# Two elementwise steps and a weight split go from VectorE to GpSimd in a state-space mixer, and the conv branch's SiLU moves ahead of the head loop

**Profiler page.** How to read it: one execution, slowest core, us unless ns; L and a number is a source line. 1 busy time by engine, 2 the same in 40 slices (tenths; PEclk the granted TensorE clock), 3 DMA queues, 4 the chain that set the end, 5 groups by cost and what they waited for, 6 DMA issues and landing times.

```text
span 2701.7 us, 40817 instructions
## 1 busy us (share of the span) xinstructions
PE 2270.4 (84%) x15160; PEld 1922.2 (71%) x15160; DVE 1719.8 (64%) x2672; ACT 1079.0 (40%) x1526; POOL 669.1 (25%) x481
## 2 busy tenths in 40 slices
PE   5998887788488767785999997667999699899997
PEld 2774555677376566675869995225999599887997
DVE  3388564477458555665547667997666766645665
ACT  3221543476432635674444332001433333445433
POOL 2320001688442016882420000872000000000000
PEclk8995898899788888997999998778999899999999
DMA  5248702699426037993405451001545254432442
GB/s 235 88 186 322 261 33 77 248 344 342 155 94 265 1 114 264 322 325 142 172 24 210 181 192 63 0 0 49 193 186 200 81 187 186 156 141 94 156 186 94
DMA packets 93047, 443.72 MB, mean 164 GB/s; under 512 B 9088, under 2 KB 25600, under 8 KB 56704
## 3 DMA queue, kind: packets, MB, share of 16 engines
q1 hardware_dynamic: 79104, 390.10, 39.6%
q0 software_dynamic: 8496, 31.99, 3.1%
q10 hardware_dynamic: 5328, 20.04, 1.8%
HBM read 401.20 MB, written 40.89 MB: 164 GB/s over the span
## 4 chain that ended last, share of the span: by engine, by line
PE 39%; DVE 6%; POOLq 2%; ACT 2%; POOL 2%; DVEq 2%; issue 1%; DMA 0%; ACTq 0%
PE bank L621 12%; PE bank L620 12%; PE bank L622 11%; DVE ring_halves L380 2%; ACT high L1224 1%; POOLq L570 1%; POOLq L575 1%; PE bank L1074 1%; POOL XT L568 1%; PE bank L1051 1%; DVEq L2282 1%; PE bank L1064 1%; POOL XT L571 1%; PE bank L1137 1%; PE bank L662 0%
## 5 line engine op out<-in xcount | busy, mean ns | idle before, releaser
L620 PE MATMUL bank<-ssdb_halves,high 128*128 128x256 f32 (+1 forms) x2080 | 611.6, 294 | 62.8 <-DVE HT_halves L1655 35.2
L621 PE MATMUL bank<-HT_halves,high 128*128 128x256 f32 (+1 forms) x2096 | 622.1, 297 | 0.0
L622 PE MATMUL bank<-ssdb_halves,ring_halves 128*128 128x256 f32 (+1 forms) x2080 | 610.6, 294 | 0.0
L380 DVE TENSOR_TENSOR ring_halves<-ring,high 128x2048 fp32r<-128x2048 f32 (+1 forms) x208 | 432.9, 2082 | 163.6 <-ACT high L1224 163.0
L380 POOL TENSOR_TENSOR ring_halves<-ring,high 128x1024 fp32r<-128x1024 f32 (+1 forms) x88 | 326.7, 3714 | 684.2 <-ACT high L1224 684.2
L1224 ACT CAST high<-ring 128x2048 fp32r<-128x2048 f32 x230 | 437.6, 1905 | 129.5 <-PE bank L622 129.5
L620 PEld LDWEIGHTS bank<-ssdb_halves,high 128*128 128x128 f32 x2080 | 396.5, 191 | 82.6 <-issue 57.0
L621 PEld LDWEIGHTS bank<-HT_halves,high 128*128 128x128 f32 x2096 | 397.7, 190 | 9.1
L622 PEld LDWEIGHTS bank<-ssdb_halves,ring_halves 128*128 128x128 f32 x2080 | 392.9, 189 | 9.7
L389 DVE TENSOR_TENSOR dring_halves<-dring,dhigh 128x1024 fp32r<-128x1024 f32 (+1 forms) x152 | 225.9, 1486 | 154.4 <-ACT dhigh L1230 148.1
L1230 ACT CAST dhigh<-dring 128x1024 fp32r<-128x1024 f32 x152 | 160.7, 1057 | 237.7 <-PE bank L622 237.7
(11 more groups left out here) (425 smaller groups left out, 4326.0 us busy)
## 6 DMA issues: line engine op xcount, KB each, us to landing
ring<-in_ffn SPq DMA_DIRECT2D x88, 1024.0 KB, 5.5
ring<-in_moe SPq DMA_DIRECT2D x64, 1024.0 KB, 7.3
ring<-in_ada SPq DMA_DIRECT2D x48, 1024.0 KB, 6.1
dring<-in_ffn_down SPq DMA_DIRECT2D x88, 512.0 KB, 3.5
dring<-in_moe_down SPq DMA_DIRECT2D x64, 512.0 KB, 4.6
ring<-in_foxin SPq DMA_DIRECT2D x24, 1024.0 KB, 4.9
ring<-in_win SPq DMA_DIRECT2D x22, 1024.0 KB, 4.8
zs_b<-x_slots POOLq DMA_DIRECT2D x32, 512.0 KB, 8.5
```

The lines of the kernel that those rows point to most:

```text
L380: eng.tensor_tensor(low, w, h, ALU.subtract).then_inc(sem(f"low_{engine}"), 1)
L620: mm(o, a[0], b[0], start=first, stop=last and bool(kw), **kw)
L621: mm(o, a[0], b[1], start=False, stop=last and bool(kw), **kw)
L622: return mm(o, a[1], b[0], start=False, stop=last, **kw)
```

**Starting point.**

- median of 3 runs: 2703.91 us (2703.38 to 2708.72)
- the profiled execution's own time: 2703.38 us
- its span in the trace: 2701.7 us
- TensorE (PE) busy: 2270.4 us, 84%
- VectorE (DVE) busy: 1719.8 us, 64%
- ScalarE (ACT) busy: 1079.0 us, 40%
- GpSimd (POOL) busy: 669.1 us, 25%
- mean granted TensorE clock: 0.907 of full speed

**Task.**

```python
def conformer_conv(u, gate, p, rows):      # conv branch: 512 channels
    v = u * jax.nn.sigmoid(gate)
    ...
    return jax.nn.silu(layer_norm(y + p["conv_b"], p["conv_ln_g"], p["conv_ln_b"]))

def mixer_output(u, gate, z, xs, bm, cm, dt, a, h0_f, h0_b, p, rows):
    conv_out = conformer_conv(u, gate, p, rows)
    y_f = ssd_chunked(xs, dt[:, :, 0], a[0], bm, cm, h0_f)     # 8 heads, 2 chunks of 128
    y_b = flip_seq(ssd_chunked(...))                           # the same from the end
    y = y_f + y_b + p["d_skip"][:, None] * xs
    ssd_out = rms_norm(y.reshape(b, l, D_SSD) * jax.nn.silu(z), p["ssd_norm_g"])
    return jnp.concatenate([conv_out, ssd_out], axis=-1) @ p["w_out"]

# in ssd_chunked, per head: the part of y that comes from the state ahead of the chunk
y_off = jnp.einsum("bclhn,bchpn,bclh->bclhp", cc, h_prev, jnp.exp(a_cum))
```

**Change tried.** All low halves of the `wout` tiles are made by GpSimd instead of VectorE. GpSimd also takes the multiplication of `off_f` and `off_b` by C for each head of stream 0, in both layers, and in layer 0 the multiplication of the centred conv branch by its reciprocal deviation (`ln_scale`); the reciprocal itself (`ln_rstd`) stays on VectorE and moves from behind the head loop of stream 1 to behind its second head. The SiLU of the conv branch leaves `mixer_norms` for `ssd` of stream 0: its very start in layer 0, and just ahead of the head loop in layer 1. In `mixer_norms` ScalarE rounds chunks 0 to 3 before the root of the SSD branch, and VectorE makes their low halves before its reciprocal.

```diff
@@ -134,7 +134,7 @@
 LONE = {"win": len(W_IN_ORDER), "rt": 0, "foxf": 0}
 HALF_D = D // TCOLS
 RAW = ("ada", "poolw")
-LOW_POOL = ("win",)
+LOW_POOL = ("win", "wout")
 LOW_BOTH = ("rt", "moe", "over")
 
 
@@ -488,13 +488,36 @@
 
         @block.gpsimd
         def _(pool):
-            def tiles(name, before=None):
+            def tiles(name, before=None, late=None):
 
                 n = dict((a, b) for a, b, _ in PLAN)[name]
                 for a in range(n):
                     if before is not None and a == 0:
                         before()
+                    if late is not None and a == n - 2:
+                        late()
                     make_low(pool, "pool", SPLIT_AT[name] + a + 2)
+
+            def during_ssd(l):
+                if l < DEPTH - 1:
+                    ln_scale(l)
+                c_decayed(l)
+
+            def ln_scale(l):
+
+                y = MIX[:, 0:4, :]
+                pool.wait_ge(*at("ln_rstd", l))
+                nc.gpsimd.tensor_tensor(y, y, rstd[:].unsqueeze(1).to_broadcast([P, 4, 2 * T]), ALU.mult)\
+                    .then_inc(*done("ln_scaled", l))
+
+            def c_decayed(l):
+
+                for h in range(HEADS):
+                    p, g = h % 2, h // 4
+                    pool.wait_ge(*at("decayed", (l, 0, h)))
+                    nc.gpsimd.tensor_tensor(off_f[:, p, :], off_f[:, p, :], HT[:, 6 + g, 0:T], ALU.mult)
+                    nc.gpsimd.tensor_tensor(off_b[:, p, :], off_b[:, p, :], HT[:, 6 + g, 0:T], ALU.mult)\
+                        .then_inc(*done("c_decayed", (l, h)))
 
             def scatter(l, blocks):
 
@@ -584,7 +607,8 @@
             make_low(pool, "pool", 0)
             make_low(pool, "pool", 1)
             for l in range(DEPTH):
-                tiles(("win", l), lambda: clear_wide(l, at("mean_square", ("mix", l))))
+                tiles(("win", l), lambda: clear_wide(l, at("mean_square", ("mix", l))),
+                      lambda: during_ssd(l))
                 tiles(("wout", l))
                 tiles(("rt", l))
                 moe(l, 2 * TB if l == 0 else TB)
@@ -1329,6 +1353,9 @@
                            scale=v(f"ln_g{l}")[:, c:c + 1])
 
             def ssd(l, s, full):
+                last = l == DEPTH - 1
+                if s == 0 and not last:
+                    ln_silu(l, 2 * T)
                 for b in range(TB):
                     act.wait_ge(*at("x_tok", (l, s, b)))
                     nc.scalar.copy(xtok[:, b, :], ps[6 + b][:]).then_inc(*done("x_tok_sb", (l, s, b)))
@@ -1350,6 +1377,8 @@
                     act_fn(rms[:, tok], ps[5][:, tok], ACT.Sqrt, bias=k("eps5")).then_inc(*done("ln_root", l))
                 if not full:
                     return
+                if s == 0 and last:
+                    ln_silu(l, T)
                 act.wait_ge(*at("acum_sb", (l, s)))
                 for h in range(HEADS):
                     p = h % 2
@@ -1373,11 +1402,10 @@
             def mixer_norms(l, tok):
                 act.wait_ge(*at("y_done", l))
                 act_fn(sq[:, 4:8, tok], MIX[:, 4:8, tok], ACT.Square).then_inc(*done("ssd_sq", l))
-                ln_silu(l, tok.stop)
-                act.wait_ge(*at("mean4", ("ssd_ms", l)))
-                act_fn(rms[:, tok], ps[6][:, tok], ACT.Sqrt, bias=k("eps6")).then_inc(*done("ssd_root", l))
-                act.drain()
                 for c in range(KC):
+                    if c == 4:
+                        act.wait_ge(*at("mean4", ("ssd_ms", l)))
+                        act_fn(rms[:, tok], ps[6][:, tok], ACT.Sqrt, bias=k("eps6")).then_inc(*done("ssd_root", l))
                     if c >= 4:
                         act.wait_ge(*at("ssd_out", (l, c - 4)))
                     nc.scalar.copy(r(HT_r[:, c, tok]), MIX[:, c, tok]).then_inc(*done("mix_high", (l, c)))
@@ -1797,12 +1825,6 @@
                 dve.wait_ge(*at("mean4", ("ln_mean", l)))
                 tt(y, y, ps[4][:, 0:n].unsqueeze(1).to_broadcast([P, 4, n]), ALU.subtract).then_inc(*done("centred", l))
 
-            def ln_scale(l, n):
-
-                dve.drain()
-                y = MIX[:, 0:4, 0:n]
-                tt(y, y, rstd[:, 0:n].unsqueeze(1).to_broadcast([P, 4, n]), ALU.mult).then_inc(*done("ln_scaled", l))
-
             def ln_rstd(l, n):
                 dve.wait_ge(*at("ln_root", l))
                 nc.vector.reciprocal(rstd[:, 0:n], rms[:, 0:n]).then_inc(*done("ln_rstd", l))
@@ -1831,7 +1853,9 @@
                     i.then_inc(*done("xw", l))
                     if not full:
                         ln_rstd(l, T)
-                        ln_scale(l, T)
+                        dve.drain()
+                        y = MIX[:, 0:4, 0:T]
+                        tt(y, y, rstd[:, 0:T].unsqueeze(1).to_broadcast([P, 4, T]), ALU.mult).then_inc(*done("ln_scaled", l))
                 else:
                     tss(nacum[:], ps[7][:, 0:32].rearrange("p (a b) -> p a b", a=2), -1.0, ALU.mult)\
                         .then_inc(*done("acum_sb", (l, s)))
@@ -1861,21 +1885,16 @@
                     dve.drain()
                     tt(mix0[:, p, 0:P], mix0[:, p, 0:P], part0[:, p, :], ALU.add)
                     tt(mix1[:, p, P:T], mix1[:, p, P:T], part1[:, p, :], ALU.add).then_inc(*done("mix_sb", (l, s, h)))
-                    if s == 0:
-                        tt(off_f[:, p, :], off_f[:, p, :], HT[:, 6 + g, 0:T], ALU.mult)
-                        tt(off_b[:, p, :], off_b[:, p, :], HT[:, 6 + g, 0:T], ALU.mult).then_inc(*done("c_decayed", (l, h)))
+                    if s == 1 and h == 1:
+                        ln_rstd(l, 2 * T)
                     if h >= 3 and h % 2:
                         take((h - 3) // 2)
                 take(3).then_inc(*done("y_stream", (l, s)))
-                if s == 1:
-                    ln_rstd(l, 2 * T)
-                    ln_scale(l, 2 * T)
 
             def mixer_norms(l, tok):
                 n = tok.stop
                 dve.drain()
                 dve.drain().then_inc(*done("y_done", l))
-                make_low(dve, "dve", SPLIT_AT["wout", l])
 
                 def lows(chunks):
 
@@ -1883,15 +1902,15 @@
                         dve.wait_ge(*at("mix_high", (l, c)))
                         tt(r(MIX_r[:, c, tok]), MIX[:, c, tok], HT_r[:, c, tok], ALU.subtract).then_inc(*done("mixed", (l, c)))
 
+                lows(range(4))
                 dve.wait_ge(*at("ssd_root", l))
+                dve.drain()
                 nc.vector.reciprocal(rstd[:, 0:n], rms[:, 0:n])
-                lows(range(4))
                 dve.drain()
                 for c in range(4):
                     y = MIX[:, 4 + c, tok]
                     stt(y, y, v(f"ssd_g{l}")[:, c:c + 1], rstd[:, 0:n], ALU.mult, ALU.mult).then_inc(*done("ssd_out", (l, c)))
                 lows(range(4, KC))
-                make_low(dve, "dve", SPLIT_AT["wout", l] + 1)
 
             def residual(name, taken, gates=None, streams=1, then=None):
 
```

**Effect.** Run time went up by 1.2%.

The changed kernel took 2738.53 us (median of four runs, 2734.57 to 2745.36), the kernel before 2703.64 us: a ratio of 1.0125 over all executions (not the quotient of these two medians), with a 95% interval of 1.0104 to 1.0146. One later execution, 3140.31 us at a mean granted clock of 0.674 against about 0.90 in the nine others of its kernel (the one in which GpSimd only writes), ran in a slow state and counts in that kernel's median but not in its ratio. The profiled executions took 2734.69 and 2703.38 us, and their spans differ by 31.3 us. From the page of the changed kernel: the span, busy time of two engines, and the group of GpSimd's weight splits (busy us, mean ns of one, idle before it).

The account below looks back on a forecast made before the run. TensorE was taken to pace stream 0's head loop, the gain lying in the mixer's end, a chain from `y_done` to chunk 4. Sum: -4.2 - 4.4 - 2.1 + 1.3 + 1.3 + 2.3 + 1.6 = -4.2 us, so 2699.7 us; range 2693 to 2705.5.

Parts of the forecast that it names:

- 1.5 us against 3.7 us a head: Stream 0's head loop: GpSimd needs an estimated 1.5 us a head for `off_f` and `off_b`, well inside a head's 3.7.
- a stall of 1.6 us for `wout` in layer 1: Layer 1's `wout`: TensorE needs 5.6 us a tile, high half (1.9) and GpSimd's low half (4.6) follow one another: 1.6 lost.
- the two engines slowing each other: Strongest way to slower (slower: 0.11): 16 heads each wait 0.6 us for GpSimd, `wout` waits double, 2711 us.
- little was to gain: Stream 0's head loop: TensorE sets the pace, busy 29 of 31 us; taking `off_f` and `off_b` from VectorE brings next to nothing.
- The reciprocal in stream 1's loop: Layer 0, middle of stream 1's loop: the 3.3 us reciprocal delays it by some 1.3 us, slack taking the rest.
- A gain of 0.8 us net of the added table load: Layer 0, between streams: stream 0's scores no longer held by VectorE's tail, 2.1 us gained; added exponential table load may cost 1.3.
- The end of layer 0's mixer: Chain from `y_done` to chunk 4: root's wait for SiLU and VectorE's four conv low halves both go, 4.2 us gained.
- layer 1's what was forecast: Layer 1's mixer end: same steps, half as wide, gain 3.6 us, and 0.8 if TensorE regains full clock sooner: 4.4.
- the SiLU in layer 1: Ahead of layer 1's heads: two table loads and 2.1 us of SiLU replace 1.1 us idle and one load: 2.3 lost.

**Why the prediction was wrong.**

The prediction was 2699.7 us, a small gain; the kernel took 2738.53 us against 2703.64. **The main cause is that VectorE's instructions with two operands in SBUF stand still while GpSimd reads.** With only the low halves of `wout` put back on VectorE the kernel took 2713.63 us. With GpSimd busy for even longer in the same place, beside the last head of each layer, but writing zeros instead of reading and subtracting, it took 2714.04 us: being busy or being late was not the harm, reading was, and by the medians these two splits a layer cost about 25 of the 35 us. In the profiled executions 20.1 of them are seen: stream 0's head loops took 40.23 and 40.24 us in the two layers and 30.17 and 30.15 with the zeros, 8.4 us of each 10.1 as VectorE's stop and 1.7 behind it, where TensorE's granted clock was 0.55 and 0.50 of full speed against 1.00. Where the other 5 us lie is not shown. With all three pieces of work back on VectorE (these splits, the products of `off_f` and `off_b`, the scaling of the conv branch) and the rest of the change kept it took 2705.28 us, 0.9990 of the kernel before with an interval of 0.9972 to 1.0007. The last 8.4 us thus go back to the products and the scaling together; no kernel puts back one of them alone.

**The step that failed: GpSimd's work was priced as if it ran beside VectorE for nothing.** The prediction asked whether GpSimd would be in time for TensorE, found 1.5 us against 3.7 us a head and a stall of 1.6 us for `wout` in layer 1, and its sum has no term for what a GpSimd instruction does to the VectorE instructions that overlap it. It named the two engines slowing each other as the way to the other side, but at 0.6 us a head and a doubled wait for `wout`, 2711 us. What happened is an exclusion for a whole instruction: 128x128 products on VectorE lasted 4.59 and 4.43 us in place of 0.34 and 0.29, beside GpSimd splits of about 4.6 us each. The length of each stop is thus set by GpSimd's instruction, not by VectorE's. The Trainium skill says this outright ("SBUF — State Buffer", section "SBUF: two separate sides": whichever starts first holds the ports for the whole instruction, and "the other fully blocks"). The traces agree: two inputs from SBUF beside a GpSimd split cost 4.59 and 4.43 us, and beside GpSimd's fills 0.34 and 0.29. The trace of the kernel before had it too, in a place the prediction used only for GpSimd's speed. These two lines start together during layer 0's `wout`, and split halves of the same later tile:

```profile
414.03 1.23 DVE L380 TENSOR_TENSOR ring_halves<-ring,high 128x1024 fp32r<-128x1024 f32 x1 [1.12 <-ACT high L1224]
414.07 3.44 POOL L380 TENSOR_TENSOR ring_halves<-ring,high 128x1024 fp32r<-128x1024 f32 x1 [241.83 <-ACT high L1224]
```

VectorE starts 0.04 us earlier and takes 1.23 us. GpSimd takes 3.44 us, which is VectorE's 1.23 and 2.21 more; half of a whole tile's 4.61 us is 2.3. A mean of 3408 ns for half a tile beside 4632 ns for a whole one, both in the list of groups, asked for a reason.

**When the splits run had moved as well.** VectorE made the first `wout` half behind the end of the head loop, by its program order. GpSimd has nothing else to do and starts as soon as the high half is there, at 369.53 us, in the middle of the last head, where TensorE has nothing left to do but wait for VectorE. The prediction has no word on this earlier start.

**`off_f` and `off_b`: right that little was to gain, wrong that it was free.** TensorE did set the pace: in the middle of the loop a head takes about 3.7 us in every kernel. But with the products on GpSimd layer 0's loop took 31.74 us (`wout` on VectorE) or 30.17 us (GpSimd writing zeros), against 27.29 us with them on VectorE. Seven of the eight heads had instructions stretched to about 1.0 and 0.8 us from 0.48 and 0.34. In layer 1 no such loss can be told: 32.25 and 30.15 us against 30.41.

**The reciprocal in stream 1's loop was mis-sized.** It was put at 1.3 us of 3.3, for slack that VectorE was thought to have. With reciprocal and scaling both on VectorE in the second head, 5.6 us of work, the loop grew by 5.3 us (26.20 against 20.93): there was nearly no slack. In the changed kernel an instruction of VectorE's third head lasted 4.62 us beside GpSimd's scaling of 4.61 us, and the loop grew by 7.0 us. What the scaling on GpSimd cost there, 1.7 us, came back between the streams.

**Between the streams the sign was right, the size short.** A gain of 0.8 us net of the added table load was forecast, and 3.1 us came (10.94 against 14.01 us); the table load did appear, 1.28 us long, behind TensorE's first exponents. With reciprocal and scaling both on VectorE the gain was 1.4 us.

**The end of layer 0's mixer gave about half, layer 1's what was forecast.** By the stages up to the router's logits 4.2 us were forecast in layer 0 and 2.0 came; in layer 1 the forecast was 4.4 us less the stall of 1.6, and 2.6 came. In layer 0 the mean of squares took 5.40 us at a granted clock of 0.69 of full speed, where it took 3.70 us at 1.00 before, so the root came later than the sum assumed. With everything on VectorE it took 3.70 us and that stage won 3.7 us. Behind a TensorE stop of 10 us one would blame the stop, but with `wout` back on VectorE, and with GpSimd writing zeros, where TensorE had stood for 1.7 us only, it took 5.40 us too; what lowered the clock there stays open.

**Right: the SiLU in layer 1 and GpSimd's pace in `wout`.** 2.3 us were forecast for the SiLU and the added table load ahead of the heads, and the stage from the router's logits to layer 1's heads, 452.54 us before, grew by 2.1 us, and by 2.2 to 2.6 in the three other kernels that have the SiLU there. A stall of 1.6 us behind GpSimd's halves was forecast in layer 1, and TensorE waited for GpSimd once, for 1.2 us.

**Ahead of the changed code:** 3.9 us of the 31.3 us between the two profiled executions came before the first changed instruction. The kernel with `wout` back on VectorE reached the same head at 299.85 us, like the kernel before with 299.84, but the one with zeros at 303.94 and the one with all on VectorE at 302.62, against 303.69 in the changed kernel. What sets this is not shown.

**What to carry to other kernels.**

Before work goes from VectorE to GpSimd, list the VectorE instructions that will overlap it: each one with two operands in SBUF can be held for the whole of a GpSimd instruction that reads, so here a 4.6 us split made a 0.3 us instruction on the critical chain last up to 4.6 us. By these runs GpSimd's idle time is worth having where VectorE is idle too, takes one of its two inputs from PSUM, or can wait; and work moved to an idle engine starts earlier than it did, which has to be looked at as a change of place. In a trace, look for an instruction that lasts many times its usual time beside a GpSimd line: VectorE's list of waits does not name it, and TensorE's names only the VectorE instruction.

**What the runs showed of the hardware.**

In these traces the exclusion goes by instruction and by operand. A VectorE instruction with one operand from PSUM and one from SBUF (and a scalar per partition, also in SBUF) ran at its usual 0.48 us in the middle of a GpSimd split of 4.59 us, in layer 1 of the changed kernel:

```profile
988.26 4.59 POOL L380 TENSOR_TENSOR ring_halves<-ring,high 128x2048 fp32r<-128x2048 f32 x1 [19.86 <-ACT high L1248]
...
989.03 0.48 DVE L1922 SCALAR_TENSOR_TENSOR XT<-bank,mod,XT 128x256 f32<-128x256 f32 x1 [2.33 <-PE bank L646]
```

Beside two GpSimd splits in a row one VectorE instruction ended behind each, in both layers: the first after 4.59 us, the next after 4.43 us. A GpSimd fill of 128x2048 that only writes took 1.8 us (a mean of 1805 ns for twelve), and the two VectorE instructions beside the fills kept their 0.34 and 0.29 us.
